# Hybrid attention layer: the pool mixer's groups in every second gate step, the meta queries' products in the last one

## The chip, the core and the metric

The kernel runs on one core of a Trainium2 chip. The metric is the device time of one execution in microseconds (us). A core has a matrix engine (TensorE, PE in the profile), whose products land in the banks of PSUM, and three engines that work on what lies there and in SBUF: VectorE (DVE), ScalarE (ACT) and GpSimd (POOL). A fifth, SyncE (SP), issues most of the DMAs. Each engine takes its instructions in the order in which they are written; between engines the program waits on semaphores that it counts itself.

## What is computed

Two layers of a decoder trunk over 272 tokens (16 learned meta tokens, then 256) of 1024 features. Each layer is half a feed-forward step, a token mixer, and half a feed-forward step. The change lies in the mixer:

```python
u_pool, q, k, v, gate_pool, gate_attn = split(rmsnorm(h) @ w_in)
y_pool = pool_mixer(u_pool, pool_w_grp, pool_scale, w_pool_proj)
y_attn = swa_attention(q, k, v, sinks) @ w_attn_proj
merged = sigmoid(gate_pool) * y_pool + sigmoid(gate_attn) * y_attn
h = h + rmsnorm(merged @ w_o)
# pool_mixer: four groups of 128 features; group g takes the mean of the last 2, 4, 8, 16 tokens
mixed = mean_of_last(u_group, window) - u_group
mixed = (mixed @ w_grp[g]) * scale      # then all four groups @ w_proj
# swa_attention: 16 query heads, 4 key heads, the last 128 keys, the meta keys, a sink
```

The meta tokens are dropped at the end, so in the last layer (layer 1) their queries are not computed.

## The kernel before

All activations lie with features on the partitions and tokens along the row, so a tile is 128 features by 272 tokens. Every weight and every operand of a large product is split into a high and a low part, and three products (high by high, high by low, low by high) are summed in PSUM. A tile over 1024 features is thus 8 x 3 = 24 products on TensorE.

In the mixer, after keys, values, queries and the pool's inputs, comes a loop of eight steps, c = 0 to 7, written out by hand on each engine. It makes the 16 tiles of the two gates, two in each step (`gate_tile`), and runs the attention between them, two heads per step.

TensorE's step c: gate tile 2c; the products with values of step c-2 (`attend(c - 2)`, from c = 2); the scores of heads 2c and 2c+1 (`scores`); the transposes of the probabilities of head 2c-2 (`turn_p`); in steps 1 to 4 one product of the pool mixer (`group(c - 1)`); in step `META_STEP` = 6, in layer 0 alone, the 16 small products of the meta queries with values (`attend_meta`); gate tile 2c+1; the transposes of head 2c-1. After the loop come the four units of the pool projection (`pool_unit`), with the last heads' work between them, and then the attention projection.

VectorE's step c: splits a weight; reads gate tile 2c from PSUM (`take_gate_tile`); adds bias and takes maxima of two heads' scores (`bias_and_max`); sums of head 2c (`invert_sum`, which waits for ScalarE's exponentials); splits the attention output of step c-2 (`take_o`, lines 1700 and 1702); splits the pool product into high and low (`take_z(c - 1)`, lines 1723 and 1725, in steps 1 to 4); reads the meta product (`take_o_meta`, in step 6); reads gate tile 2c+1; sums of head 2c+1; and in steps 0 to 3 subtracts the pool's input from its mean (`mix(c)`). GpSimd's step c: in steps 0 to 3 the running sums of one pool group (`window`, lines 1988 and 1992), then the two heads' normalisation.

The chain of one pool group is window (GpSimd), mix (VectorE), group (TensorE), take_z (VectorE). All four groups use the same columns of one PSUM bank, `small`, so group g waits for take_z(g - 1). `attend_meta` writes other columns of that bank and waits until all four take_z are done; so does the first pool unit:

```python
def attend_meta(l):
    pe.wait_ge(s0_step, (l + 1) * S0_STEPS)
    pe.wait_ge(v_ready, 2 * l + 2)
    pe.wait_ge(zlo_ready, (l + 1) * GROUPS)
...
pe.wait_ge(zlo_ready, (l + 1) * GROUPS)
pe.wait_ge(biased, (l + 1) * HEADS)
pool_unit(0)
```

Of the kernel before, what the change touches and what calls it, by code (L numbers as in the profile page):

```python
# [42 lines left out]
GROUPS = len(POOL_WINDOWS)  # L43
# [42 lines left out]
T_KV, T_Q, T_POOL, T_GATE, T_PP, T_AP, T_WO = 52, 56, 64, 68, 84, 92, 100  # L86
TILES = 160
# [6 lines left out]
TR0 = FFN_LAG - 4  # L94
# [82 lines left out]
def trunk(nc, x_columns, norm_columns, norm_g, ffn_w_in, ffn_w_out, w_in, pool_w_grp, w_pool_proj,  # L177
          sinks, w_attn_proj, w_o, geometry, out):
    with ExitStack() as ctx:
# [139 lines left out]
        tile_read = sem("tile_read")  # L319
# [55 lines left out]
        mixed_ready = sem("mixed_ready")  # L375
# [176 lines left out]
        def _(pe):  # L552
# [375 lines left out]
            def after_kv(l, t0):  # L928

                x_hi, x_lo = x_of(l, 1)  # L930

                for n in range(1, 4):

                    unit(U_Q + n, l, T_Q + 2 * n, Q_BANKS[n], (8, 6, 4, 4)[n], KD, x_hi, x_lo, t0=t0, fresh=n == 1)
                    if n == 2:
                        turn_v(l)

                unit(U_POOL, l, T_POOL, (2, 3), 2, KD, x_hi, x_lo)
                if meta_queries(l):
                    scores0(l)  # L940
                unit(U_POOL + 1, l, T_POOL + 2, (0, 1), 4, KD, x_hi, x_lo)

                def gate_tile(m):
                    if m % 2 == 0:
                        unit_split(U_GATE + m // 2, l)
                    tile_free(T_GATE + m, l, 2)
                    unit_tile(U_GATE + m // 2, l, m % 2, m % 2, KD, x_hi, x_lo, t0)

                for c in range(KD):
                    gate_tile(2 * c)  # L950
                    if c >= 2:
                        attend(c - 2, l)
                    scores(c, l)
                    if c >= 1:
                        turn_p(2 * c - 2, l)
                    if 1 <= c <= GROUPS:
                        group(c - 1, l)
                    if c == META_STEP and meta_queries(l):
                        attend_meta(l)
                    gate_tile(2 * c + 1)  # L960
                    if c >= 1:
                        turn_p(2 * c - 1, l)

                def pool_unit(m):
                    unit(U_PP + m, l, T_PP + 2 * m, (2 * (m % 2), 2 * (m % 2) + 1), 2 if m == 0 else 4,
                         GROUPS, z_hi, z_lo, t0=t0)
# [4 lines that stand above are left out]
                attend(KD - 2, l)  # L971
                turn_p(HEADS - 2, l)
                pool_unit(1)
                turn_p(HEADS - 1, l)
                pool_unit(2)
                attend(KD - 1, l)
                pool_unit(3)
                if meta_queries(l):
                    pe.wait_ge(o_meta_ready, l + 1)
                pe.wait_ge(olo_ready, (l + 1) * KD)  # L980
                for m in range(4):
                    b = 2 * (m % 2)
                    unit(U_AP + m, l, T_AP + 2 * m, (b, b + 1), 4, KD, o_hi, o_lo, t0=t0)
                x_hi, x_lo = x_of(l, 2)
                deep_pair(U_WO, l, x_hi, x_lo, lambda k: x_tile(2 * KD + k, l), t=T_WO, t0=t0)
                unit(U_WO + 2, l, T_WO + 4, (0, 1), 4, KD, x_hi, x_lo, t0=t0)
                unit_split(U_WO + 3, l)
                tile_free(T_WO + 6, l, 4)
                unit_tile(U_WO + 3, l, 0, 2, KD, x_hi, x_lo, t0)

                tile_free(T_WO + 7, l, 4)
                unit_tile(U_WO + 3, l, 1, 3, KD, x_hi, x_lo, t0)
                sum_part(3, l, 0)
                sum_part(3, l, 1)
                b, b_out = EARLY_BANKS[1]
                early_products(1, l, U_FFN_IN[1], 0, b, t0)
                spread_rms(3, l)
                early_products(1, l, U_FFN_IN[1], 1, b_out, t0)
                ffn(1, l, t0)
# [338 lines left out]
        def _(dve):  # L1338
# [451 lines left out]
            for l in range(DEPTH):  # L1790
                if l > 0:
                    layer_columns(l)
                ffn(0, l)
                split_lo(41, l)
                mean_square(2, l)
                take_rms(2, l)
                take(U_K, F_KV, l, KVQ_BANKS[0:2], lambda j, ps: with_early(0, l, KVQ_BANKS[0], kT[:, 0, :], r) if j == 0
                     else dve.tensor_tensor(kT[:, j, :], ps, r[:, :], ALU.mult))
                take(U_V, F_KV + 1, l, (2, 3), lambda j, ps: dve.tensor_tensor(vT[:, j, :], ps, r[:, :], ALU.mult))
                dve.wait_ge(tile_read, l * TILES + T_KV + 1 + TR0)  # L1800
                take_q(0, l)
                spread_v(l)
                split_lo(42, l)
                split_lo(43, l)
                for n in range(1, 4):
                    take_q(n, l)
                    split_lo(43 + n, l)
                take_pool(0, l)
                if meta_queries(l):
                    softmax0_shift(l)  # L1810
                split_lo(47, l)
                take_pool(1, l, lambda: split_lo(48, l))
                for c in range(KD):
                    split_lo(49 + c, l)
                    take_gate_tile(2 * c, l)
                    bias_and_max(2 * c, l)
                    bias_and_max(2 * c + 1, l)
                    invert_sum(2 * c, l)
                    if c >= 2:
                        take_o(c - 2, l)  # L1820
                    if 1 <= c <= GROUPS:
                        take_z(c - 1, l)
                    if c == 0 and meta_queries(l):
                        softmax0_sum(l)
                    if c == 1 and meta_queries(l):
                        softmax0_scale(l)
                    if c == META_STEP and meta_queries(l):
                        take_o_meta(l)
                    take_gate_tile(2 * c + 1, l)
                    invert_sum(2 * c + 1, l)  # L1830
                    if c < GROUPS:
                        mix(c, l)
                split_lo(57, l)
                gated(0, 0, U_PP, F_PP, l)
                take_o(KD - 2, l)
                split_lo(58, l)
                gated(0, 1, U_PP + 1, F_PP + 1, l)
                gated(0, 2, U_PP + 2, F_PP + 2, l)
                take_o(KD - 1, l)
                split_lo(59, l)  # L1840
                gated(0, 3, U_PP + 3, F_PP + 3, l)
                split_lo(60, l)
                for n in range(4):
                    split_lo(61 + n, l)
                    gated(KD, n, U_AP + n, F_AP + n, l)
                    if n >= 1:
                        merge_lo(2 * n - 2, l)
                        merge_lo(2 * n - 1, l)
                merge_lo(6, l)
                merge_lo(7, l)  # L1850
                split_lo(65, l)

                def add_and_root():
                    add_square_6(3, l)
                    split_lo(68, l)
                    post_rms(3, l)

                def take_y(n, between=None):
                    b = 2 * (n % 2)
                    take(U_WO + n, F_WO + n, l, (b, b + 1), lambda j, ps: dve.tensor_copy(y[:, 2 * n + j, :], ps),  # L1860
                         (l * NORMS + 4) * KD if n == 3 else None, between)

                early_lows(1, l, 0, g_cur[:, 4 * KD:5 * KD])
                take_y(0)
                take_y(1)
                early_lows(1, l, 1, g_out[:, KD:2 * KD])
                take_y(2, lambda: split_lo(66, l))
                split_lo(67, l)
                take_y(3, add_and_root)
                boundary(1, l, l * 4 * KD + 3 * KD, g_cur[:, 4 * KD:5 * KD])  # L1870
                ffn(1, l)
# [61 lines left out]
        def _(pool):  # L1933
# [74 lines left out]
            for l in range(DEPTH):  # L2008
# [7 lines left out]
                pool.memset(s0[:, :, :], 0.0).then_inc(consts, 1)  # L2016
                pool.wait_ge(consts, l + 2)
                for c in range(KD):
                    if c < GROUPS:
                        pool.wait_ge(tile_read, l * TILES + T_POOL + c + 1 + TR0)  # L2020
                        if c >= 1:
                            pool.wait_ge(mixed_ready, l * GROUPS + c)
                        window(c, l)
                    normalise(2 * c, l)
                    normalise(2 * c + 1, l)
                for m in range(KD):
# [12 lines left out]
CUT_TILES = 1  # L2039
EARLY_BANKS, SPREAD_BANK = ((6, 0), (0, 2), (0, 2)), 1  # L2040

META_STEP = 6
HIGH_FIRST = 2
SUM_AT, SPREAD_AT = (6, 3), (7, 2)
NEXT_SPLIT_AT = (3, 4, 5, 6)
# [52 lines left out]
```

## Time and profile before

| | |
|---|---|
| time, median of 3 runs | 1172.51 us (1171.82 to 1173.37) |
| the profiled execution: time, span in the profile | 1172.02 us, 1170.2 us |
| PE busy | 1160.6 us, 99% of the span |
| DVE, ACT, POOL busy | 734.0, 554.6, 430.2 us |
| DMA, mean | 169 GB/s |

The span is what the profile shows; the 1.8 us that the execution takes beyond it lie around it. A busy share tells little of who is waited for. The order of reading is from the busy engine, through its steps, to the instants at which two engines meet. The loop's eight steps lie at 256 to 331 us in layer 0 and at 843 to 915 us in layer 1.

### The profile page before, as it was taken

How to read it: one execution, taken by the hardware profiler on the slowest of the kernel's cores; microseconds unless marked ns; L12 is line 12 of the kernel's file. 1: busy time of each engine (PE TensorE's matmuls, PEld its weight loads, DVE VectorE, ACT ScalarE, POOL GpSimd, SP SyncE). 2: the span in 40 equal slices, each digit the busy share in tenths (PEclk: the TensorE clock that was granted, in tenths of full speed). 3: DMA queues.
4: the chain of work that ended last, by engine and by line, in shares of the span. 5: the costliest groups of instructions: out<-in, count | busy, mean ns of one | idle time of the engine just before them, and what ended most of it. 6: DMA issues, size and time to landing. Idle time of an engine off the chain costs nothing.

```text
span 1170.2 us, 23880 instructions
## 1 busy us (share of the span) xinstructions
PE 1160.6 (99%) x9269; PEld 1133.2 (97%) x9269; DVE 734.0 (63%) x1145; ACT 554.6 (47%) x818; POOL 430.2 (37%) x486
## 2 busy tenths in 40 slices
PE   9999999999999999999999999999999999999997
PEld 8999999999999999999999999999999999999986
DVE  7655546968566865544586555459676668755542
ACT  7433335637554643333554333355376546543441
POOL 1945500007211286541109645000073122965500
PEclk9999999999999999999999999999999999999999
DMA  8854458372365365535646553573733753654540
GB/s 289 265 180 157 148 176 235 116 233 80 91 178 183 109 207 182 176 122 182 210 131 203 185 165 125 189 227 118 251 92 91 197 164 121 221 198 161 192 168 36
DMA packets 197934, 197.58 MB, mean 169 GB/s; under 512 B 4448, under 2 KB 191200, under 8 KB 197856
## 3 DMA queue, kind: packets, MB, share of 16 engines
q1 hardware_dynamic: 197712, 196.44, 53.3%
q8 instruction: 55, 0.90, 0.3%
q14 instruction: 23, 0.19, 0.1%
q10 hardware_dynamic: 144, 0.05, 0.0%
HBM read 195.43 MB, written 1.05 MB: 168 GB/s over the span
## 4 chain that ended last, share of the span: by engine, by line
PE 92%; issue 3%; DVE 2%; ACT 1%; DMA 0%; POOL 0%; SPq 0%; DVEq 0%; ACTq 0%; POOLq 0%
PE bank L563 27%; PE bank L565 27%; PE bank L564 27%; PE bank L826 2%; PE bank L828 2%; PE bank L827 2%; DVE w_lo L1347 1%; PE bank L915 1%; PE bank L910 1%; PE bank L869 1%; PE bank L599 1%; PE bank L598 1%; PE bank L880 1%; PE bank L626 0%; PE bank L872 0%
## 5 line engine op out<-in xcount | busy, mean ns | idle before, releaser
L563 PE MATMUL bank<-x_hi,w_hi 128*128 128x272 f32 (+1 forms) x1991 | 573.3, 288 | 0.8 <-DVE w_lo L1756 0.7
L565 PE MATMUL bank<-x_hi,w_lo 128*128 128x272 f32 (+1 forms) x1991 | 567.4, 285 | 0.0
L564 PE MATMUL bank<-x_lo,w_hi 128*128 128x272 f32 (+1 forms) x1991 | 566.3, 284 | 0.0
L1027 ACT ACTIVATE w_hi<-raw 128x2048 fp32r<-128x2048 f32 (+3 forms) x201 | 339.1, 1693 | 403.1 <-PE bank L565 383.5
L1347 DVE TENSOR_TENSOR w_lo<-raw,w_hi 128x2048 fp32r<-128x2048 f32 (+3 forms) x203 | 421.4, 2081 | 142.5 <-ACT w_hi L1027 142.2
L563 PEld LDWEIGHTS bank<-x_hi,w_hi 128*128 128x128 f32 x1991 | 374.9, 188 | 2.0 <-issue 1.2
L564 PEld LDWEIGHTS bank<-x_lo,w_hi 128*128 128x128 f32 x1991 | 375.6, 189 | 0.3
L565 PEld LDWEIGHTS bank<-x_hi,w_lo 128*128 128x128 f32 x1991 | 374.9, 188 | 0.0
L1968 POOL TENSOR_TENSOR hid_hi<-silu,up_r 128x272 f32 x88 | 142.1, 1615 | 149.3 <-DVE up_r L1543 143.2
L565 PE MATMUL bank<-hid_hi,w_lo 128*128 128x272 f32 x528 | 151.3, 287 | 0.0
L563 PE MATMUL bank<-hid_hi,w_hi 128*128 128x272 f32 x528 | 151.3, 287 | 0.0
L564 PE MATMUL bank<-hid_lo,w_hi 128*128 128x272 f32 x528 | 151.3, 286 | 0.0
L1543 DVE TENSOR_TENSOR up_r<-bank,r 128x272 f32<-128x272 f32 x88 | 38.3, 439 | 103.6 <-PE bank L565 86.5
L563 PEld LDWEIGHTS bank<-hid_hi,w_hi 128*128 128x128 f32 x528 | 99.5, 188 | 0.0
L564 PEld LDWEIGHTS bank<-hid_lo,w_hi 128*128 128x128 f32 x528 | 99.5, 188 | 0.0
L565 PEld LDWEIGHTS bank<-hid_hi,w_lo 128*128 128x128 f32 x528 | 99.5, 188 | 0.0
L1973 POOL TENSOR_TENSOR hid_lo<-hid_f,hid_hi 128x272 f32 x88 | 87.7, 997 | 20.0 <-POOL hid_f L1970 20.0
L1535 DVE TENSOR_TENSOR gate_r<-bank,r 128x272 f32<-128x272 f32 x85 | 36.5, 438 | 88.0 <-PE bank L565 87.7
L1970 POOL TENSOR_TENSOR hid_f<-silu,up_r 128x272 f32<-128x272 f32 x88 | 84.3, 958 | 0.0
L1957 POOL TENSOR_TENSOR rt<-var,half 128x3 f32<-128x3 f32 x6 | 6.1, 1015 | 159.4 <-DVE var L1393 159.4
L1953 POOL TENSOR_TENSOR acc<-acc,sq 128x272 f32<-128x272 f32 x20 | 22.8, 1139 | 95.5 <-ACT sq L1037 94.4
L2004 POOL TENSOR_TENSOR acc<-s,stats 128x16 f32<-128x16 f32 x64 | 19.0, 296 | 88.0 <-DVE stats L1696 87.7
(219 smaller groups left out, 1323.4 us busy)
## 6 DMA issues: line engine op xcount, KB each, us to landing
raw<-in_ffn_w_in SPq DMA_DIRECT2D x84, 1024.0 KB, 5.1
raw<-in_w_in SPq DMA_DIRECT2D x24, 1024.0 KB, 5.6
raw<-in_ffn_w_out SPq DMA_DIRECT2D x24, 768.0 KB, 4.2
raw<-in_ffn_w_out SPq DMA_DIRECT2D x24, 640.0 KB, 3.9
raw<-in_ffn_w_out SPq DMA_DIRECT2D x10, 1024.0 KB, 5.0
raw<-in_w_in SPq DMA_DIRECT2D x16, 512.0 KB, 5.4
raw<-in_w_attn_proj SPq DMA_DIRECT2D x32, 256.0 KB, 4.5
raw<-in_w_o SPq DMA_DIRECT2D x8, 1024.0 KB, 5.5
```

The lines of the kernel that those rows point to most:

```text
L563: pe.matmul(ps[:, t0:T], w[0], a_hi[:, t0:T], start=start, stop=False)
L564: pe.matmul(ps[:, t0:T], w[0], a_lo[:, t0:T], start=False, stop=False)
L565: return pe.matmul(ps[:, t0:T], w[1], a_hi[:, t0:T], start=False, stop=stop)
L826: pe.matmul(ps[:, :], hid_hi[:, k, cols], w[0], start=k == 0, stop=False)
L827: pe.matmul(ps[:, :], hid_hi[:, k, cols], w[1], start=False, stop=False)
L1027: last = act.activation(hi, w, ACT.Copy)
L1347: last = dve.tensor_tensor(lo, w, hi.bitcast(F32), ALU.subtract)
L1535: dve.tensor_tensor(gate_r[:, j, :], bank[4 * (unit // 2 % 2) + j if banks is None else banks[j]][:, 0:T], r[:, :], ALU.mult).then_inc(til ...
L1543: dve.tensor_tensor(up_r[:, j, :], bank[banks[j]][:, 0:T], r[:, :], ALU.mult).then_inc(tile_read, 1)
L1968: pool.tensor_tensor(hid_hi[:, ds(i * 2 + j, 1), :].rearrange("p o t -> p (o t)"), silu[:, j, :], up_r[:, j, :], ALU.mult).then_inc(hid_hi ...
L1970: pool.tensor_tensor(hid_f[:, j, :], silu[:, j, :], up_r[:, j, :], ALU.mult).then_inc(hf_ready, 1)
L1973: pool.tensor_tensor(hid_lo[:, ds(i * 2 + j, 1), :].rearrange("p o t -> p (o t)"), hid_f[:, j, :], hid_hi[:, ds(i * 2 + j, 1), :].rearrang ...
```

## The change

The four pool groups run in steps 1, 3, 5 and 7 on TensorE and VectorE in place of 1, 2, 3 and 4; their windows and mixes in steps 0, 2, 4 and 6 in place of 0 to 3. `META_STEP` is 7 in place of 6, so that `attend_meta` follows `group(3)` directly on TensorE, and `take_o_meta` follows `take_z(3)` directly on VectorE. The number and the size of all instructions stay.

```diff
@@ TensorE, step c
                     if c >= 1:
                         turn_p(2 * c - 2, l)
-                    if 1 <= c <= GROUPS:
-                        group(c - 1, l)
+                    if c % 2 == 1:
+                        group(c // 2, l)
                     if c == META_STEP and meta_queries(l):
                         attend_meta(l)
                     gate_tile(2 * c + 1)
@@ VectorE, step c
                     if c >= 2:
                         take_o(c - 2, l)
-                    if 1 <= c <= GROUPS:
-                        take_z(c - 1, l)
+                    if c % 2 == 1:
+                        take_z(c // 2, l)
...
-                    if c < GROUPS:
-                        mix(c, l)
+                    if c % 2 == 0:
+                        mix(c // 2, l)
@@ GpSimd, step c
-                    if c < GROUPS:
-                        pool.wait_ge(tile_read, l * TILES + T_POOL + c + 1 + TR0)
-                        if c >= 1:
-                            pool.wait_ge(mixed_ready, l * GROUPS + c)
-                        window(c, l)
+                    if c % 2 == 0:
+                        g = c // 2
+                        pool.wait_ge(tile_read, l * TILES + T_POOL + g + 1 + TR0)
+                        if g >= 1:
+                            pool.wait_ge(mixed_ready, l * GROUPS + g)
+                        window(g, l)
                     normalise(2 * c, l)
                     normalise(2 * c + 1, l)
...
-META_STEP = 6
+META_STEP = 7
```

## Rows read from the trace of the kernel before

**Rows 1.** The page: busy time of the engines, and the chain that ended last
```profile
PE 1160.6 (99%) x9269; PEld 1133.2 (97%) x9269; DVE 734.0 (63%) x1145; ACT 554.6 (47%) x818; POOL 430.2 (37%) x486
PE 92%; issue 3%; DVE 2%; ACT 1%; DMA 0%; POOL 0%; SPq 0%; DVEq 0%; ACTq 0%; POOLq 0%
```

**Rows 2.** Layer 0, steps 4 to 7: stretch, length, busy us by engine, PEclk, DMA
```profile
293.24:302.68 9.44, 9.44 (x76) 8.67 (x75) 7.43 (x20) 6.03 (x20) 2.64 (x8) 1.00 0.18 57
302.68:311.67 8.99, 8.99 (x75) 8.29 (x74) 4.84 (x18) 5.27 (x17) 2.64 (x8) 1.00 0.50 117
311.67:321.89 10.22, 10.22 (x107) 9.33 (x106) 5.31 (x20) 5.27 (x17) 2.64 (x8) 1.00 0.45 105
321.89:330.91 9.02, 9.02 (x74) 8.33 (x74) 4.87 (x18) 5.27 (x17) 2.63 (x8) 1.00 0.52 118
```

**Rows 3.** TensorE's timeline, layer 0, step 7: start us, duration us, instruction
```profile
323.46 0.63 PE L872 MATMUL bank<-kT,y 64*128 64x144 f32 x3
...
324.32 0.37 PE L563 MATMUL bank<-x_hi,w_hi 128*128 128x272 f32 x1
...
327.73 0.37 PE L563 MATMUL bank<-z_hi,w_hi 128*128 128x272 f32 x1
```

**Rows 4.** VectorE's timeline, layer 0, step 7; in brackets idle before, and releaser
```profile
324.13 0.50 DVE L1685 CUSTOM_DVE_ANT_0 s<-bank,geo,minus_sink 128x272 f32<-128x272 f32 x1 [1.49 <-PE bank L872]
...
326.21 0.16 DVE L1694 TENSOR_TENSOR stats<-stats 128x2 f32<-128x2 f32 x1 [0.58 <-ACT stats L1195]
...
326.49 0.40 DVE L1700 CAST o_hi<-bank 128x256 fp32r<-128x256 f32 x1
326.93 0.42 DVE L1702 TENSOR_TENSOR o_lo<-bank,o_hi 128x256 fp32r<-128x256 f32 x1
```

**Rows 5.** VectorE's timeline, layer 0, step 3: take_o and take_z behind it
```profile
289.46 0.42 DVE L1702 TENSOR_TENSOR o_lo<-bank,o_hi 128x256 fp32r<-128x256 f32 x1
289.80 0.49 DVE L1723 TENSOR_SCALAR z_hi<-bank,scale_cur 128x272 fp32r<-128x272 f32 x1
290.33 0.50 DVE L1725 SCALAR_TENSOR_TENSOR z_lo<-bank,scale_cur,z_hi 128x272 fp32r<-128x272 f32 x1
```

**Rows 6.** GpSimd's timeline, layer 0: the largest window, and the idle time in step 6
```profile
283.61 0.66 POOL L1988 TENSOR_TENSOR tmp<-pool_u 128x287 f32<-128x287 f32 x1
...
288.60 0.22 POOL L1992 TENSOR_TENSOR tmp<-tmp,geo 128x16 f32<-128x16 f32 x1
...
316.43 0.21 POOL L2004 TENSOR_TENSOR acc<-s,stats 128x16 f32<-128x16 f32 x1 [5.95 <-DVE stats L1696]
```

**Rows 7.** TensorE's timeline, layer 1, step 7: gate tile 15, first pool unit
```profile
908.48 0.36 PE L563 MATMUL bank<-x_hi,w_hi 128*128 128x256 f32 x1
...
911.75 0.36 PE L563 MATMUL bank<-z_hi,w_hi 128*128 128x256 f32 x1
```

**Rows 8.** VectorE's timeline, layer 1, step 7: the end of take_o
```profile
911.09 0.42 DVE L1702 TENSOR_TENSOR o_lo<-bank,o_hi 128x256 fp32r<-128x256 f32 x1
```

**Rows 9.** Stretches behind the kernel's last matmul, columns as in rows 2
```profile
1164.00:1165.00 1.00, 0.02 (x1) 0.00 (x0) 1.00 (x3) 0.69 (x2) 0.00 (x0) 1.00 0.00 0
...
1166.00:1166.20 0.20, 0.00 (x0) 0.00 (x0) 0.17 (x4) 0.00 (x0) 0.00 (x0) 0.97 0.97 369
1166.20:1168.00 1.80, 0.00 (x0) 0.00 (x0) 1.54 (x3) 0.00 (x0) 0.00 (x0) 0.50 0.23 88
```

**Rows 10.** Two lines' instructions at the kernel's start: min/median/max ns, first and last start
```profile
L1004 PE MATMUL bank<-r x8: 634/634/793, 1.2 to 4.4; 128*128 128x256 f32 x8
...
L637 PE MATMUL bank<-x_hi,w_hi x2: 428/496/563, 4.7 to 5.1; 128*128 128x272 f32 x2
...
L637 PE MATMUL bank<-x_hi,w_lo x2: 290/290/290, 5.7 to 5.8; 128*128 128x272 f32 x2
```

**Rows 11.** First and last 30 us of the span, columns as in rows 2
```profile
0.00:30.00 30.00, 27.99 (x199) 26.68 (x200) 21.99 (x42) 21.09 (x38) 6.01 (x14) 1.00 0.89 291
...
1140.00:1170.00 30.00, 24.02 (x106) 19.54 (x105) 9.57 (x20) 3.88 (x7) 0.00 (x0) 0.94 0.09 35
```

## The prediction, made before the changed kernel was run

> **What bounds the kernel now.** I read the page first, then the loop by steps, then the two engines' timelines side by side. On the page TensorE is busy for 1160.6 of 1170.2 us and carries 92% of the chain that ended last [rows 1]. It leaves 9.6 us free. The first 30 us hold 2.0 of them and the last 30 us 6.0 [rows 11], the 0.2 us beyond 1170.0 the rest of the end; so all that lies between, some 1100 us, has at most 1.4 us without a matmul. Whatever takes TensorE's time there, or makes it wait, lengthens the kernel by about as much, and an edit that only moves work gains nothing unless it fills one of these few gaps.
>
> The stretches by step show whether the loop has such gaps. In steps 4 to 7 of layer 0 TensorE's busy time equals the stretch each time [rows 2]. What separates the steps is their work: step 5 has neither a pool product nor a meta product and takes 8.99 us; step 4 has one pool product and takes 9.44, so a group costs TensorE 0.45 us; step 6 has the meta products and takes 10.22, so these cost 1.23. The other engines are far from full there (VectorE 4.8 to 7.4 us of a step, GpSimd 2.6). So before the change nothing on TensorE waits for a pool group, and spreading the groups has no wait to remove.
>
> **The change part by part.** Counts and sizes of instructions stay, and no DMA and no weight split moves. Four groups at 0.45 us and one set of meta products at 1.23 us change their step and stay on TensorE: the sum of the moves is zero in both layers.
>
> *The windows and mixes.* GpSimd now runs its largest window in step 6, between the normalisations of steps 5 and 6. That window took 5.2 us (283.61 to 288.82), and GpSimd sits idle for 5.95 us exactly there [rows 6], with its input, the mix of step 4, long done. It fits with 0.7 us over. If it did not, only head 12's normalisation would be late, whose transposes come at the end of a step later. The mix in an even step adds one VectorE instruction that stood in the steps before, and VectorE has room. I cost both at nothing, and the gain of emptier steps 1 to 4 at nothing too, since TensorE did not wait there.
>
> *The new wait in layer 0.* This decides. `attend_meta` waits until all four take_z are done. Before, the last of them was two steps back. Now group 3, take_z of group 3 and the meta products all stand in step 7, and TensorE has nothing between the group and the wait. Behind the waiting instruction on its queue stand gate tile 15 and everything after it, so no other work can fill the time.
>
> When does TensorE arrive? Behind the transposes of head 12 the next product began at 324.32 [rows 3]. With the group in between, TensorE is at the wait at 324.32 + 0.45 = 324.77. When does VectorE release it? Its order in step 7 is bias and maxima of heads 14 and 15, sums of head 14, take_o, take_z. The bias began at 324.13, released by the scores that ended at 324.09 [rows 3, 4]; the sums came at 326.21, held for 0.58 us by ScalarE's exponentials; take_o's second half began at 326.93 [rows 4]. None of it depends on the group, so it stays where it was. From the start of take_o's second half to the end of take_z took 290.83 - 289.46 = 1.37 us in step 3 [rows 5]. So take_z ends at 326.93 + 1.37 = 328.30. With 0.04 us for the signal (scores to bias, 324.09 to 324.13) that is a wait of 328.34 - 324.77 = 3.57, about 3.5 us. Its bounds: 3.2, if take_z runs without the pipelining overlap and queue effects of step 3, to 3.9, if it is as late against the scores as in a crowded step. I take 3.5, as every row is from the step itself or from the same pair of operations.
>
> VectorE then waits in `take_o_meta` for the meta products, and gate tile 15 is read later. Its readers follow TensorE by 3.5 us as well, and nobody gets to wait twice.
>
> *The new wait in layer 1.* No meta products there, but the first pool unit waits for the same four take_z. In between stand gate tile 15 and four transposes. The unit's first product began at 911.75 [rows 7]; with the group before it, 912.20. take_z ends at 911.09 + 1.37 = 912.46 [rows 5, 8], with the signal 912.50. So the cover, 3.27 us from 908.48 to 911.75, is just too short: 0.3 us of wait. Bounds 0 and 0.6.
>
> *TensorE's clock.* A wait of 3.5 us is longer than any gap that TensorE has between its first and its last products, and the trace shows what idleness does. Behind the last matmul, which ended at 1164.02, the granted clock stayed at full speed to 1166.2, 2.2 us, and then stood at 0.50, which is the 1.2 GHz level [rows 9]. At the start, where TensorE had been idle before its first matmul at 1.2 us, matmuls of 256 columns took 634 ns, and products of 272 columns took 428 to 563 ns at 4.7 to 5.1 us, and 290 ns from 5.7 on [rows 10]: some 4.3 us of work at the lower level until the rise. So in a wait of 3.5 us I expect the fall, and some time of half speed behind it. Its price lies between 0 (no fall) and half of 4.3, 2.15 us. Part of that time passes in the wait itself, and the 1.1 us of meta products are tiny (16 columns), not bound by columns; half of the 3.2 us that are left is 1.6 us. I take that, nearer to the start's row than to zero, since the idle time exceeds the 2.2 us of the end.
>
> The Trainium skill says the same of the engine in "TensorE: Matmul & The Clock Gate", Part 1 (the HAM clock gate): the throttled state is the default, and activity releases it. By that rule a queue that is held up pays a second time when it resumes. With it the sum is 1177.9 us, without it 1176.3; rows 9 and 10 agree with it, and no row of this trace shows such a fall in mid-kernel.
>
> **The sum.** 0 (moves) + 3.5 (layer 0) + 0.3 (layer 1) + 1.6 (clock) = 5.4 us. The profiled execution took 1172.0 us, with 1.8 us around its span, 0.5 us less than the median of 1172.5. Added to the median: 1177.9 us. Nothing later takes it back: the stages behind are TensorE's own, with at most 1.4 us of gaps in all.
>
> **The rivals.**
> A. *The wait alone, no fall of the clock.* For it: the 3.5 us are not much beyond 2.2, and matmuls stand close on both sides. Against it: rows 9. It gives 1172.5 + 3.8 = 1176.3, with the bounds of the two waits 1175.7 to 1177.0.
> B. *A second stretch of low clock, or a later rise.* TensorE resumes with tiny products and may stay at the lower level longer than it did at the start, where large ones ran. If it lasted twice the 4.3 us, the price is 4.3: 1172.5 + 3.8 + 4.3 = 1180.6.
> C. *The wait is covered, so not slower.* If the four take_z were done by 324.77, TensorE would pass the wait, and the kernel would stay at 1172.5. That needs VectorE's take_z 3.5 us earlier, ahead of the sums of head 14, which wait for the exponentials; it decides as soon as take_z ends later than 0.45 us after the transposes. Against it stands VectorE's written order, and the scores' end at 324.09 from which its whole step starts. A gain besides could only come from the 1.4 us of gaps.
> D. *Part of the delay is absorbed later.* A transfer or a wait that does not hang on TensorE would have to be late by itself; the gaps bound it at 1.4 us: 1172.5 + 5.4 - 1.4 = 1176.5.
>
> **How the numbers follow.** The forecast (both waits and the fall) has 0.62, A 0.20, B 0.08, C 0.06, D 0.04. Its own spread is 1176.8 (shorter slow time) to 1179.2. The range goes from 1175.7, the foot of A, to 1179.8: it takes in the forecast, A and D, and leaves out C and most of B. A measurement of this kernel tells about 0.2%, 2.3 us, from no change. The forecast, A, B and D, 0.94 together, are all above 1174.9. I keep back 0.01 for faster, which no row here speaks for: slower by over 0.2% 0.93, within 0.2% 0.06 (C), faster by over 0.2% 0.01.
>
> **What the profile afterwards would show.** TensorE's first idle time in layer 0's loop, in step 7, ahead of the meta products (line 896), some 3.5 us long, released by VectorE's z_lo at line 1725; step 7 of layer 0 some 8.99 + 0.45 + 1.23 + 3.5 + 1.6 = 15.8 us long; step 6 without meta products near 9.0; the granted clock below 1.00 in or behind that wait, with products of 272 columns above 400 ns; in layer 1 at most half a us of idle time ahead of the first pool unit, released by the same line; steps 1 to 6 still without gaps. I am wrong if the meta products start right behind group 3, if gaps appear in the even steps (the window or the mix too late), or if the time behind the wait is given back in the projections.

## The result, and the profile of the changed kernel

The changed kernel takes 1178.76 us (median of five executions, 1178.51 to 1180.54) against 1172.51 (also five, 1171.82 to 1173.37): a ratio of 1.0059, 95% interval 1.0048 to 1.0070, so 6.25 us slower. The forecast was 1177.9 us in a range of 1175.7 to 1179.8.

The page of the changed kernel: the busy times, and the chain by engine, to be held against [rows 1].

```profile
span 1178.2 us, 23880 instructions
PE 1165.2 (99%) x9269; PEld 1137.3 (97%) x9269; DVE 733.5 (62%) x1145; ACT 554.6 (47%) x818; POOL 434.2 (37%) x486
...
PE 92%; issue 3%; DVE 3%; ACT 1%; DMA 0%; POOL 0%; SPq 0%; DVEq 0%; ACTq 0%; POOLq 0%
```

The counts of instructions are the same. TensorE is busy 4.6 us longer and idle 3.4 us longer, together the 8.0 us by which the span grew. The page alone can't say more: busy time grew although no matmul was added.

The loop's last steps in layer 0, changed kernel: stretch, length, busy us of PE, PEld, DVE, ACT and POOL, granted clock, DMA. The granted clock is the share of TensorE's full speed in the stretch: 1.00 is 2.4 GHz, 0.50 is 1.2. The first row is step 6, the second is step 7 whole; the five behind it are step 7's parts.

```profile
311.04:320.03 8.99, 8.99 (x74) 8.30 (x73) 5.45 (x19) 5.28 (x17) 5.62 (x12) 1.00 0.52 119
320.03:337.26 17.23, 13.82 (x109) 12.69 (x108) 6.38 (x22) 5.27 (x17) 2.64 (x8) 0.80 0.27 62
...
320.03:323.17 3.14, 3.14 (x24) 2.17 (x23) 1.65 (x7) 0.42 (x2) 0.00 (x0) 1.00 0.32 95
323.17:326.58 3.41, 0.00 (x1) 0.03 (x1) 2.59 (x10) 2.24 (x11) 1.32 (x4) 0.99 1.06 219
326.58:328.41 1.83, 1.82 (x33) 1.79 (x33) 0.00 (x0) 0.00 (x0) 0.00 (x0) 0.50 0.01 2
328.41:333.33 4.92, 4.92 (x24) 4.92 (x22) 0.58 (x2) 0.00 (x0) 0.00 (x0) 0.50 0.00 0
333.33:337.26 3.93, 3.93 (x33) 3.79 (x32) 1.55 (x4) 2.60 (x6) 1.32 (x4) 1.00 0.01 4
```

Step 7 took 9.02 us before [rows 2] and takes 17.23 now. 0.45 and 1.23 us of the difference are the group and the meta products that moved in. The rest, 6.5 us, has two parts, and each has its rows here: 3.41 us in which TensorE does nothing, and two stretches at half the clock behind it. Up to step 7 there is no idle time: in the first row PE's busy time equals the stretch, as in all of the loop before it.

TensorE's timeline around the wait, changed kernel:

```profile
322.55 0.62 PE L925 MATMUL bank<-pool_u,w_grp 128*128 128x272 f32 x2
326.58 1.89 PE L896 MATMUL bank<-sq,v_meta 16*64 16x16 f32 x32 [3.41 <-DVE z_lo L1725]
328.41 0.59 PE L563 MATMUL bank<-x_hi,w_hi 128*128 128x272 f32 x1
...
333.11 0.38 PE L565 MATMUL bank<-x_hi,w_lo 128*128 128x272 f32 x1
333.33 0.29 PE L563 MATMUL bank<-x_hi,w_hi 128*128 128x272 f32 x1
```

VectorE's timeline at the same time, in answer to [rows 4, 5]:

```profile
322.27 0.50 DVE L1685 CUSTOM_DVE_ANT_0 s<-bank,geo,minus_sink 128x272 f32<-128x272 f32 x1 [1.49 <-PE bank L872]
...
324.35 0.16 DVE L1694 TENSOR_TENSOR stats<-stats 128x2 f32<-128x2 f32 x1 [0.57 <-ACT stats L1195]
...
325.07 0.42 DVE L1702 TENSOR_TENSOR o_lo<-bank,o_hi 128x256 fp32r<-128x256 f32 x1
325.41 0.49 DVE L1723 TENSOR_SCALAR z_hi<-bank,scale_cur 128x272 fp32r<-128x272 f32 x1
325.94 0.50 DVE L1725 SCALAR_TENSOR_TENSOR z_lo<-bank,scale_cur,z_hi 128x272 fp32r<-128x272 f32 x1
```

VectorE's rows have the same distances as in step 7 and step 3 before: from the bias to the end of z_lo 4.17 us, of which 0.57 is waiting for ScalarE. TensorE's wait ends 0.14 us after z_lo.

The profiled execution took 1180.0 us, 8.0 more than that of before; at layer 1's first pool unit it is 6.71 us behind (911.75 [rows 7], now 918.46), and the last 1.3 us come in the last feed-forward step, by a difference of pace that stands between other profiles too, whether or not they have the change (at the end of the document). So the median, 6.25, is the better measure of what the change costs, and the loops show where.

### The profile page after: what moved, and what is told of

It reads as the page before. It is cut to its first block, busy times and chain, and to the rows that moved or that the text cites. A ratio compares the mean times of both kernels' runs of the same rounds, so it can differ in the third digit from the quotient of the medians.

```text
span 1178.2 us, 23880 instructions
## 1 busy us (share of the span) xinstructions
PE 1165.2 (99%) x9269; PEld 1137.3 (97%) x9269; DVE 733.5 (62%) x1145; ACT 554.6 (47%) x818; POOL 434.2 (37%) x486
## 4 chain that ended last, share of the span: by engine, by line
PE 92%; issue 3%; DVE 3%; ACT 1%; DMA 0%; POOL 0%; SPq 0%; DVEq 0%; ACTq 0%; POOLq 0%
PE bank L563 27%; PE bank L565 26%; PE bank L564 26%; PE bank L826 2%; PE bank L828 2%; PE bank L827 2%; DVE w_lo L1347 1%; PE bank L915 1%; PE bank L910 1%; PE bank L869 1%; PE bank L599 1%; PE bank L598 1%; PE bank L880 0%; PE bank L626 0%; PE bank L872 0%
## 5 line engine op out<-in xcount | busy, mean ns | idle before, releaser
L1973 POOL TENSOR_TENSOR hid_lo<-hid_f,hid_hi 128x272 f32 x88 | 84.3, 958 | 20.0 <-POOL hid_f L1970 20.0
L1970 POOL TENSOR_TENSOR hid_f<-silu,up_r 128x272 f32<-128x272 f32 x88 | 88.7, 1008 | 0.0
```

Source lines behind the costliest of these rows:

```text
L1970: pool.tensor_tensor(hid_f[:, j, :], silu[:, j, :], up_r[:, j, :], ALU.mult).then_inc(hf_ready, 1)
L1973: pool.tensor_tensor(hid_lo[:, ds(i * 2 + j, 1), :].rearrange("p o t -> p (o t)"), hid_f[:, j, :], hid_hi[:, ds(i * 2 + j, 1), :].rearrang ...
```

## The experiments

The theory: the cost is two waits for the last take_z, 3.4 us in layer 0 (nothing else on TensorE's queue to run) and 0.3 us in layer 1 (short cover), and a fall of TensorE's clock that the first of them brings. The rivals: the crowding of later steps by windows and mixes; the meta products' new place by itself; and a loss behind the wait that is not the clock's.

### The meta products' step alone

```diff
 # the kernel before
-META_STEP = 6
+META_STEP = 7
```

> The kernel before with META_STEP 7 alone; the pool groups stay in steps 1 to 4. If the loss comes from the wait for the last take_z, that wait is over two steps earlier here: TensorE has no idle time ahead of line 896 (at most 0.2 us), the clock stays at 1.00 through the loop, and the time is 1172.5 us within 0.5. If the meta products in the last step cost by themselves (less cover behind them), the time is above 1173.5.

Measured: 1172.15 us, against 1172.37 of the kernel before on the same chip; ratio 0.9998 (0.9989 to 1.0008). TensorE does not wait for z_lo, and line 896 begins 0.2 us after the transposes, as it did in step 6. The later place of the meta products costs nothing by itself. Only together with the later group does TensorE wait.

### The meta products behind gate tile 15

```diff
 # the changed kernel, TensorE, step c
-                    if c == META_STEP and meta_queries(l):
-                        attend_meta(l)
                     gate_tile(2 * c + 1)
                     if c >= 1:
                         turn_p(2 * c - 1, l)
+                    if c == META_STEP and meta_queries(l):
+                        attend_meta(l)
 # VectorE, step c: take_o_meta behind take_gate_tile(2 * c + 1) and invert_sum(2 * c + 1)
```

> The changed kernel, with the meta products (and their reading by VectorE) put behind gate tile 15 and the transposes of head 13 in the same step. The groups, windows and mixes stay in every second step. If the loss is the uncovered wait and the clock's fall behind it, 3.4 us of products now lie between group 3 and the wait: idle time ahead of line 896 at most 0.5 us, no fall of the clock in the loop, 0.3 us in layer 1 as before, time 1172.8 to 1173.6 us. If it is the crowding of the later steps by windows and mixes, the time stays above 1176.

Measured: 1172.62 us, ratio 1.0003 (0.9994 to 1.0012). TensorE's timeline around the meta products in this kernel:

```profile
326.52 0.27 PE L886 MATMUL bank<-ident,acc 128*128 128x128 f32 x1
326.80 1.11 PE L896 MATMUL bank<-sq,v_meta 16*64 16x16 f32 x32
327.84 0.39 PE L563 MATMUL bank<-z_hi,w_hi 128*128 128x272 f32 x1
```

No wait for z_lo is left in layer 0, and the meta products take 1.04 us to the next product, not 1.83. The same work of gate tile 15, put ahead of the wait, is the whole difference of 6.1 us to the changed kernel. Groups, windows and mixes stand in every second step here as there, so their crowding is not the cause. The 0.3 us of layer 1 are still there (911.92 to 912.26 at the first pool unit). The time is a little below what was expected, which the interval does not tell apart.

### The wait filled with work that is thrown away

```diff
 # the changed kernel, TensorE, step 7, layer 0
                     if c == META_STEP and meta_queries(l):
+                        tile_free(T_GATE + 15, l, 2)
+                        for k in range(KD):
+                            products(bank[1], weights(U_GATE + 7, k, 1), x_hi[:, k, :], x_lo[:, k, :], k == 0, k == KD - 1, t0)
                         attend_meta(l)
```

> The changed kernel, with gate tile 15 of layer 0 computed twice: once, its result written over, between group 3 and the meta products, and again in its place. That adds 24 products (2.97 us) inside the wait. If a part of the loss is the lower clock behind the idle time, the idle time falls to some 0.5 us, the clock stays at 1.00, products of 272 columns take 290 ns behind the meta products, and the time falls though work was added: 1172.5 + 3.5 (wait, now mostly filled) + 0.3 (layer 1) = 1176.3 us, against 1178.8 of the changed kernel. If the clock has no part in the time, it stays at 1178.8 or rises.

Measured: 1176.07 us (1175.85 to 1177.56), ratio 1.0035 (1.0022 to 1.0049). With 24 products more the kernel is 2.7 us faster than the changed one. Its stretches around the wait, columns as above, then the start of gate tile 15 proper on TensorE:

```profile
326.00:327.00 1.00, 0.54 (x12) 0.36 (x11) 0.57 (x2) 0.00 (x0) 0.28 (x1) 1.00 0.71 144
327.00:328.00 1.00, 1.00 (x31) 0.97 (x28) 0.10 (x1) 0.00 (x0) 0.00 (x0) 1.00 0.00 0
328.00:329.00 1.00, 1.00 (x9) 1.00 (x9) 0.48 (x2) 0.00 (x0) 0.00 (x0) 1.00 0.00 0
```

```profile
PE bank L896 <- DVE z_lo L1728: 0.5, 1, 0.5
```

```profile
327.79 0.39 PE L563 MATMUL bank<-x_hi,w_hi 128*128 128x272 f32 x1
328.02 0.28 PE L564 MATMUL bank<-x_lo,w_hi 128*128 128x272 f32 x1
```

The second fence is the list of waits. TensorE idles 0.5 us, its clock stays at 1.00, and the products behind the meta products take 0.28 us in place of 0.43. The meta products begin as late as in the changed kernel, since VectorE releases them then. So the time is split: about 3.7 us (1176.07 against 1172.37) are the two waits, and 2.7 us the clock. The profiles give the clock's price directly: from the first meta product to layer 0's first pool unit it is 4.46 us here (326.75 to 331.21) and 7.48 in the changed kernel (326.58 to 334.06), 3.0 us more for the same work. The products are slow just where the granted clock is 0.50, down to the one that straddles its rise (0.38 us at 333.11, 0.29 from 333.33 on), which leaves no loss behind the wait besides the clock's.

### take_z ahead of the exponentials' sums

```diff
 # the changed kernel, VectorE, step c
                     bias_and_max(2 * c + 1, l)
+                    if c == KD - 1:
+                        take_z(c // 2, l)
                     invert_sum(2 * c, l)
                     if c >= 2:
                         take_o(c - 2, l)
-                    if c % 2 == 1:
+                    if c % 2 == 1 and c < KD - 1:
                         take_z(c // 2, l)
```

> The changed kernel, with take_z ahead of the sums of head 14 and of take_o in step 7 on VectorE (both layers). If the wait is VectorE's written order, which puts take_z behind ScalarE's exponentials, take_z now ends 1.0 us behind the maxima of head 15, at about 324.8 in the changed kernel's trace in place of 326.4: the idle time ahead of line 896 is 1.8 to 1.9 us in place of 3.4, and layer 1 has none ahead of the first pool unit. Time 1172.5 + 1.9 = 1174.4 if so short an idle time leaves the clock up, 1176 to 1177.5 if it falls nevertheless. If the wait is for the pool product itself, nothing changes: 1178.8.

Measured: 1176.20 us, ratio 1.0027 (1.0018 to 1.0036), eleven executions from 1174.07 to 1178.10. The wait, and the clock in the profiled execution (1178.10 us):

```profile
PE bank L896 <- DVE z_lo L1725: 1.7, 1, 1.7
```

```profile
325.00:326.00 1.00, 1.00 (x31) 1.00 (x31) 0.75 (x3) 0.41 (x3) 0.92 (x3) 0.73 1.14 223
...
331.00:332.00 1.00, 1.00 (x6) 1.00 (x6) 0.00 (x0) 0.00 (x0) 0.00 (x0) 0.50 0.00 0
332.00:333.00 1.00, 1.00 (x9) 1.00 (x8) 0.67 (x3) 0.29 (x1) 0.11 (x1) 0.86 0.00 0
```

The wait is shorter by the 1.7 us that take_z moved, so VectorE's written order sets that part of its length; 1.7 us remain even with take_z ahead. In layer 1 no wait is left (916.50 to 916.53). An idle time of 1.7 us was followed by a fall of the clock: by the two rows with a share, at about 325.5, some 0.6 us after TensorE had resumed, and it rose at about 332.3. From the first meta product to the first pool unit it is 7.55 us here (324.88 to 332.43), 3.1 more than in the filled wait. The profiled execution is 6.1 us longer than the profile before (spans of 1176.3 and 1170.2): 1.7 of wait, 3.1 of this fall, and 1.2 of a second fall of the clock in layer 1, shown under both moves. The lowest execution, 1174.07, is what the wait alone would give (1172.4 + 1.7 = 1174.1). No such execution was profiled, so that the clock stayed up in it is read from its time alone.

### Half of the filling

The same edit as in the filled wait, with `range(KD // 2)`: 12 products more, 1.5 us.

> The changed kernel, with the first half of gate tile 15 of layer 0 (12 products, 1.5 us) computed once more between group 3 and the meta products, its result written over. The idle time is 3.4 - 1.5 = 1.9 us, as in the kernel with take_z ahead, but the meta products start as late as in the changed kernel. Without a fall of the clock the time is that of the filled wait, 1176.1 us; with a fall in some executions only, they spread from 1176 to 1179.5, with a median near 1177.5. If a shorter idle time makes the fall no rarer, the median is that of the changed kernel, 1178.8.

Measured: 1177.42 us, ratio 1.0041 (1.0029 to 1.0053), six executions from 1175.63 to 1180.51. The wait is 1.9 us in the profile. Its granted clock:

```profile
326.00:327.00 1.00, 0.61 (x21) 0.64 (x23) 0.24 (x1) 0.00 (x0) 0.00 (x0) 1.00 0.25 45
327.00:328.00 1.00, 1.00 (x20) 0.97 (x18) 0.43 (x2) 0.00 (x0) 0.00 (x0) 0.83 0.00 0
...
330.00:331.00 1.00, 1.00 (x6) 1.00 (x6) 0.00 (x0) 0.00 (x0) 0.00 (x0) 0.50 0.06 16
331.00:332.00 1.00, 1.00 (x10) 1.00 (x9) 0.00 (x0) 0.00 (x0) 0.00 (x0) 0.96 0.00 0
```

The clock fell after TensorE had resumed, at about 327.7, and stood low for 3.4 us, half as long as in the profiled execution of the changed kernel. It cost 1.6 us: 6.02 from the first meta product to the first pool unit (326.39 to 332.41), against 4.46 in the filled wait. The median lies between the filled wait and the changed kernel, as expected for a fall in some executions or of varying length. With six executions and one profile the share of falls can't be given.

### Layer 1 alone

The kernel before, with every second step for groups, windows and mixes in layer 1 only.

> The kernel before, with the pool groups, windows and mixes in every second step in layer 1 alone; layer 0 and META_STEP as before. If layer 1's part is the short cover of take_z by gate tile 15, TensorE idles 0.3 us ahead of the first pool unit of layer 1 and nowhere else in the two loops, the clock stays up, and the time is 1172.4 + 0.3 = 1172.7 us, too little to tell from no change by time alone. If spreading the groups costs elsewhere (windows, mixes), the time is above 1173.5.

Measured: 1172.72 us, ratio 1.0002 (0.9993 to 1.0011), too little for the time to tell. TensorE's timeline, layer 1, at the first pool unit:

```profile
912.05 0.27 PE L886 MATMUL bank<-ident,acc 128*128 128x128 f32 x1
912.38 0.39 PE L563 MATMUL bank<-z_hi,w_hi 128*128 128x256 f32 x1
```

Before, the product began 0.03 us after that transpose (911.72 and 911.75); here it is 0.33. The 0.3 us are there, and nothing else in the loops is.

### Both moves

The changed kernel, with the meta products behind gate tile 15 and take_z ahead of the sums.

> The changed kernel, with the meta products behind gate tile 15 and the transposes of head 13, and take_z ahead of the sums in step 7. If the two waits are all that the change costs, none is left: no idle time of TensorE ahead of line 896 nor ahead of layer 1's first pool unit beyond 0.1 us, the clock up, time 1172.4 us as before the change, within 0.5. If spreading the groups gains anything by itself, the time is below 1171.9; if it costs, above 1173.

Measured: 1172.51 us, ratio 1.0001 (0.9992 to 1.0009). The same two rows of its layer 1:

```profile
912.33 0.27 PE L886 MATMUL bank<-ident,acc 128*128 128x128 f32 x1
912.36 0.36 PE L563 MATMUL bank<-z_hi,w_hi 128*128 128x256 f32 x1
```

0.03 us again, and in layer 0 TensorE does not wait for z_lo. With both waits gone, the spread groups cost nothing and gain nothing. None of these kernels beats the kernel before.

The clock stays up through both loops, as expected, but not to the end. In layer 1, behind the mixer, TensorE waits three quarters of a us for VectorE in every one of these kernels. In this execution the clock fell there; the same instruction in the kernel before is the last row:

```profile
976.60 0.47 PE L737 MATMUL bank<-ident,rt 128*128 128x128 f32 x1 [0.76 <-DVE rt L1409]
```

```profile
976.00:977.00 1.00, 0.40 (x2) 0.40 (x3) 0.74 (x4) 0.03 (x1) 0.00 (x0) 0.80 1.00 307
977.00:978.00 1.00, 1.00 (x7) 1.00 (x6) 0.80 (x3) 0.00 (x0) 0.00 (x0) 0.50 0.70 197
```

```profile
975.99 0.32 PE L737 MATMUL bank<-ident,rt 128*128 128x128 f32 x1 [0.75 <-DVE rt L1409]
```

From this row to the next pair of matmuls of line 740 it is 18.20 us here (to 994.80) and 16.99 in the kernel before (to 992.98), so the fall costs 1.2 us. The profile of take_z ahead has the same fall, at 980.8; the other eight have none there. The same idle time stands in all ten profiles, with and without the change. Why the clock fell in these two alone, which share the edit of take_z, is not shown.

### The changed kernel once more

> The changed kernel itself once more, for a second profile of the same wait. If the wait is set by the order of the program and the clock's fall by the idle time, the wait is 3.4 us again within 0.1, and only the place and the length of the stretch at 1.2 GHz differ: the executions lie between 1176.3 (no fall) and 1180.6 us, and the span of each follows its mean granted clock. If the loss behind the wait has another cause, the executions agree with one another as those of the kernel before do, whatever their clock.

Measured: 1178.95 us (1178.39 to 1179.59), ratio 1.0052 (1.0038 to 1.0067). The list of waits and the granted clock of its profiled execution:

```profile
PE bank L896 <- DVE z_lo L1725: 3.4, 1, 3.4
```

```profile
324.00:325.00 1.00, 0.00 (x0) 0.00 (x0) 0.55 (x3) 1.00 (x6) 0.14 (x1) 1.00 1.07 234
325.00:326.00 1.00, 0.00 (x0) 0.00 (x0) 0.93 (x3) 0.48 (x3) 1.00 (x4) 0.53 1.12 226
...
331.00:332.00 1.00, 1.00 (x7) 1.00 (x7) 0.00 (x0) 0.00 (x0) 0.00 (x0) 0.55 0.00 0
332.00:333.00 1.00, 1.00 (x11) 1.00 (x10) 0.00 (x0) 0.00 (x0) 0.00 (x0) 1.00 0.00 0
```

The wait is the same to 0.1 us. The clock fell earlier, at about 325.1, 1.8 us into the wait, and rose at about 331.9, so that more of the low stretch passed while TensorE waited anyway. From the first meta product to the first pool unit it is 6.80 us (326.65 to 333.45), so the fall cost 2.3 us here against 3.0 in the first profile. None of the nine executions of the changed kernel came near 1176.3, where a wait without a fall would end; the lowest took 1178.39. Part of what was expected did not show: the mean clock, given to three digits, is too coarse to order the executions (1178.55 us has the lowest, 0.995).

## Why the prediction was right, and where it was off

*What bounds the kernel, and the moves at nothing: held.* TensorE's steps 1 to 6 stay without gaps, step 6 takes 8.99 us where near 9.0 was forecast, and the kernel with both moves shows that spreading groups, windows and mixes is worth nothing either way. The largest window runs in step 6 from 309.98 to 314.12, ahead of the normalisation at 315.81.

*The wait in layer 0: held.* Forecast 3.5 us with bounds of 3.2 to 3.9, measured 3.41, and released by the instruction that was named. Of the bounds, the lower had a reason that points the other way: without the overlap in rows 5, take_z would end later and the wait be longer. The way to 3.5 was to place the new instructions on VectorE's old timeline, where nothing ahead of them depended on the moved group. The runs add that its length follows VectorE's order (3.4 to 1.7 us when take_z moves up) and that it vanishes when gate tile 15 and four transposes stand ahead of it.

*The wait in layer 1: held.* Forecast 0.3 us, measured 0.31 in the changed kernel (918.12 to 918.46, less the usual 0.03) and 0.30 alone.

*The clock: the fall was right, its price too small.* The term of 1.6 us came from 4.3 us at the low level, less 1.1 us for the meta products, halved. By the medians it is 2.7 us (1178.76 against 1176.07 of the filled wait), by the two profiles 3.0 and 2.3. The first profile shows where the term fell short. First, the meta products were taken as not slowed; they took 1.83 us to the next product against 1.04, which costs 0.8. Secondly, the low level lasted from about 326.5 to 333.3, 6.8 us, and nearly all of it passed with TensorE at work: 21 products of gate tile 15 took 4.92 us, at 0.23 each, against 2.6 at the full clock (2.97 us for 24), which costs 2.3. The start of the kernel, from which the 4.3 us were taken, showed only the part after its first matmul. So the upper bound of this term, 2.15, was too little, and the measured price lies between it and rival B's 4.3. That the total still fell inside the forecast's own spread is in part luck: the waits in it reach 4.5 us at their upper bounds, 0.8 above the 3.7 that were measured, and the clock used part of that room.

The rule of the Trainium skill that was weighed there ("TensorE: Matmul & The Clock Gate", Part 1: activity releases the throttle) agrees with the trace: 0.50 from the end of the wait until TensorE had been at work for 6.8 us. The price comes from the rows of this case.

*The rivals.* A (no fall) did not occur in nine executions at 3.4 us of idle time; at 1.7 us the lowest execution has the time of the wait alone. B was right in part: the low level lasted longer than the 4.3 us at the start, though not twice as long, and the tiny products were slowed too. C did not occur: the kernel with take_z ahead of the sums, the order that C asked for, has it 1.7 us earlier, not 3.5, and still waits 1.7. D fell: layer 0's first pool unit starts 6.33 us later (327.73 [rows 3], now 334.06), and layer 1's 6.71 us later, with the 0.3 us added there. Nothing was absorbed between.

## What to carry to other kernels

A wait on a busy engine's queue costs what the releasing engine's own order makes it, less the work that stands between the request and the wait on the waiting queue; so put independent work between them, here one gate tile, before looking for anything else. To forecast such a wait, lay the moved instructions on the other engine's old timeline and look for what they stand behind. An idle time of TensorE in mid-kernel can have a second price behind it, and the price does not follow the wait's length: falls of the clock cost 3.0 and 2.3 us behind waits of 3.4, 3.1 behind 1.7, 1.6 behind 1.9 and 1.2 behind 0.76. In the long wait, work that is thrown away brought 2.7 us back.

## What the runs showed of the hardware that was not expected

An idle time as short as 0.76 us was followed by a fall of the clock to 1.2 GHz in two profiled executions, and the same idle time in eight others was not. The fall can come after TensorE is back at work (some 0.6 us after at 1.7 us of idle time, 1.3 us after at 1.9). Behind the waits of layer 0 the small meta products follow at once; whether that idle time alone, with large products behind it, would bring the fall was not tried. The meta products alone do not: the clock stays at 1.00 in the loop of the kernel before and of the kernel with their step alone moved. The low stretches were 3.4 us (idle time 1.9 and 0.76) and 6.8 us (idle time 3.4 and 1.7) long. Together with the next point they let one kernel spread by 4 to 5 us from execution to execution (1174.07 to 1178.10, 1175.63 to 1180.51).

In the last feed-forward step the profiled executions run at two paces, both at the full clock. The start of the last matmuls of line 740 and of the first product of line 826, kernel before, then changed kernel:

```profile
992.98 0.43 PE L740 MATMUL bank<-ident,rt 128*128 128x128 f32 x2
1102.07 0.40 PE L826 MATMUL bank<-w_hi,hid_hi 128*128 128x512 f32 x1
```

```profile
999.72 0.43 PE L740 MATMUL bank<-ident,rt 128*128 128x128 f32 x2
1110.01 0.40 PE L826 MATMUL bank<-w_hi,hid_hi 128*128 128x512 f32 x1
```

That is 109.09 us in the one and 110.29 in the other. All ten profiles lie within 0.05 us of one of the two. The kernel before, META_STEP alone, the filled wait, take_z ahead and both moves have the shorter time, the other five the longer one. The filled wait has the change in both layers and the shorter time, so the pace does not follow the change. The kernel before was profiled once, so that its own executions, from 1171.66 to 1173.82 us over all runs, run at both paces is not shown; they spread by enough. What sets the pace was not tried and stays open.
